# Removal keys and keys stored side by side, one preparation product per head and chunk

### What is the reference?

```python
def step(S, inp):
    r_t, w_t, k_t, v_t, kk_t, a_t = inp
    sa = jnp.einsum('bhvk,bhk->bhv', S, -kk_t)
    S = S * w_t[:, :, None, :] + sa[..., None] * (kk_t * a_t)[:, :, None, :] + v_t[..., None] * k_t[:, :, None, :]
    return S, jnp.einsum('bhvk,bhk->bhv', S, r_t)
S_fin, out = lax.scan(step, wkv0, (tm(rh), tm(wh), tm(kh), tm(vh), tm(kk), tm(ah)))
```

### What does the change do?

In scratch memory B and K become one tensor BK, per channel and chunk 128 numbers: for the first head of a pair B then K, for the second K then B. The input stage writes it with four half-height products per item (K and B, each for channels 0 to 63 and 64 to 127) where there were two of full height, and stores it with one transfer where there were two. The M product takes its stationary operand from inside BK. In the recurrence each head and chunk has one product, 64 rows by 128 stationary columns against 192 moving columns (decay, R, A), where there were two: B against 128 and K against 192. The results land in the same places; the product of B with A, which nothing reads, is formed in addition. The loads of B and K for a block become one.

```diff
--- before.py
+++ after.py
@@ -1502,10 +1502,9 @@
         self.smp, self.pcs = sb("od_smp", [P, 5, KD, DB]), sb("od_pcs", [P, PAIRS, CHUNKS])
         self.w = sb("od_w", [P, 2, KD, AW])
         self.big = sb("od_big", [P, BIG])
-        blocks = lambda ap, n: ap.rearrange("p (n a b t) -> p n a b t", n=n, a=QP, b=QP)
         one = QP * QP * CL
 
-        self.B, self.K = blocks(self.big[:, 0:2 * one], 2), blocks(self.big[:, 2 * one:4 * one], 2)
+        self.BK = self.big[:, 0:4 * one].rearrange("p (m a b n) -> p m a b n", m=2, a=QP, b=QP)
         self.DRA = self.big[:, 4 * one:13 * one].rearrange("p (m i a b t) -> p m i a b t", m=DEEP, i=3, a=QP, b=QP)
         self.KB = self.w[:, 1].rearrange("p k n -> p (k n)").rearrange("p (m a b h t) -> p m a b h t", m=2, a=QP, b=QP, h=2)
 
@@ -1523,6 +1522,12 @@
     def by_channel(self, g, name, m):
         gr, qd = divmod(m, QUADS)
         return g[name].rearrange("(p q) t -> q p t", q=P)[:, gr * QP:(gr + 1) * QP, qd * QP * CL:(qd + 1) * QP * CL].rearrange("q p (c t) -> q p c t", t=CL)
+
+    def keys(self, g, m):
+
+        gr, qd = divmod(m, QUADS)
+        of = g["BK"].rearrange("(p q) c n -> q p c n", q=P)[:, gr * QP:(gr + 1) * QP, qd * QP:(qd + 1) * QP]
+        return self.BK[:, m % 2].rearrange("q a b n -> q a (b n)"), of.rearrange("q p c n -> q p (c n)")
 
     def decays(self, nc, m):
         gr, qd = divmod(m, QUADS)
@@ -1555,7 +1560,9 @@
 
         one = lambda at: big[:, at * N:(at + 1) * N]
         two = lambda at: big[:, at * N:(at + 2) * N].rearrange("p (s n) -> p s n", s=2)
-        r_sb, k_sb, ex, em, A, R, B, K, Mst = (two(2 * i) for i in range(9))
+        r_sb, k_sb, ex, em, A, R = (two(2 * i) for i in range(6))
+        BK = big[:, 12 * N:16 * N].rearrange("p (s c x t) -> p s c x t", s=2, x=2, t=CL)
+        Mst = two(16)
         cs, ep, sq, nrm, kkn, tk, b_ = (one(18 + i) for i in range(7))
         prod = two(25)
         ea = big[:, EA_AT:EA_AT + 6 * N].rearrange("p (s i n) -> p s i n", s=3, i=2)
@@ -1689,10 +1696,10 @@
                     sp.dma_start(rows_of("R"), R[:, y % 2, 0:n]).then_inc(r_out[y % 2], 16)
                     sp.wait_ge(A_d, y + 1)
                     sp.dma_start(rows_of("A"), A[:, y % 2, 0:n]).then_inc(o_out[y % 2], 16)
-                    sp.wait_ge(K_d, y + 1)
-                    sp.dma_start(rows_of("K"), K[:, y % 2, 0:n]).then_inc(o_out[y % 2], 16)
-                    sp.wait_ge(B_d, y + 1)
-                    sp.dma_start(rows_of("B"), B[:, y % 2, 0:n]).then_inc(o_out[y % 2], 16)
+                    sp.wait_ge(K_d, 2 * y + 2)
+                    sp.wait_ge(B_d, 2 * y + 2)
+                    sp.dma_start(g["BK"][ct * P:(ct + 1) * P, lo // CL:(lo + n) // CL].rearrange("q c n -> q (c n)"),
+                                 BK[:, y % 2, 0:n // CL].rearrange("q c x t -> q (c x t)")).then_inc(o_out[y % 2], 16)
                 if x >= 3:
                     y = x - 3
                     ct, q = item(y)
@@ -1708,7 +1715,7 @@
                     load_vg(0 if x == 21 else 1)
 
             for i in range(2):
-                sp.wait_ge(o_out[i], 48 * ITEMS // 2)
+                sp.wait_ge(o_out[i], 32 * ITEMS // 2)
                 sp.wait_ge(r_out[i], 16 * ITEMS // 2)
                 sp.wait_ge(m_out[i], 16 * ITEMS // 2)
             sp.wait_ge(b_mm, ITEMS)
@@ -1775,8 +1782,7 @@
                 sp.wait_ge(Dt_d, 2)
                 sp.wait_ge(D_out, 160)
                 for m in range(2):
-                    for name, buf in (("B", sh.B), ("K", sh.K)):
-                        sp.dma_start(buf[:, m], sh.by_channel(g, name, m)).then_inc(first_in, 16)
+                    sp.dma_start(*sh.keys(g, m)).then_inc(first_in, 16)
 
             def load_first_reads():
 
@@ -1841,7 +1847,7 @@
             sp.wait_ge(shift_out, 32 + 16 * 8)
             sp.wait_ge(T_out, 64)
             sp.wait_ge(none_out, 32)
-            sp.wait_ge(first_in, 16 * 6)
+            sp.wait_ge(first_in, 16 * 4)
             sp.wait_ge(first_d, 1)
             for i in range(2):
                 sp.wait_ge(g_out[i], 32 * 8)
@@ -1956,12 +1962,12 @@
                 if z >= 0:
                     q = item(z)[1]
                     pe.wait_ge(A_d, z + 1)
-                    pe.wait_ge(B_d, z + 1)
+                    pe.wait_ge(B_d, 2 * z + 2)
                     pe.wait_ge(M_ev, z) if z else pe.wait_ge(lo_ev, 2 * ITEMS)
                     for k in range(PROMPT[q] // CL):
                         cc = slice(k * CL, (k + 1) * CL)
                         for h in range(2):
-                            last = nc.tensor.matmul(ps_M[half(h), cc], B[half(h), z % 2, cc], A[half(h), z % 2, cc], start=True, stop=True)
+                            last = nc.tensor.matmul(ps_M[half(h), cc], BK[half(h), z % 2, k, h], A[half(h), z % 2, cc], start=True, stop=True)
                     last.then_inc(m_mm, 1)
                     pe.wait_ge(prod_d, z + 1)
                     sel = same.rearrange("p (h d) -> p h d", h=2)[:, :, 0]
@@ -2049,8 +2055,8 @@
                         act.wait_ge(pc_d, x)
                     nc.scalar.activation(ep[:, 0:n], cs[:, 0:n], ACT.Exp, scale=DECAY).then_inc(ep_d, 1)
                     if x >= 2:
-                        act.wait_ge(B_d, x - 1)
-                        act.wait_ge(K_d, x - 1)
+                        act.wait_ge(B_d, 2 * (x - 1))
+                        act.wait_ge(K_d, 2 * (x - 1))
                     nc.scalar.activation(em[:, p, 0:n], cs[:, 0:n], ACT.Exp, scale=-DECAY).then_inc(em_d, 1)
                     act.wait_ge(csx_d, x + 1)
                     nc.scalar.activation(ex[:, p, 0:n], ex[:, p, 0:n], ACT.Exp, scale=DECAY).then_inc(ex_d, 1)
@@ -2166,7 +2172,7 @@
                     step(nc.gpsimd.tensor_tensor(tk[:, 0:wd], k_sb[:, y % 2, 0:wd], tk[:, 0:wd], ALU.mult), k2_d, y + 1)
                     pool.wait_ge(kkn_d, y + 1)
                     if y:
-                        pool.wait_ge(B_d, y)
+                        pool.wait_ge(B_d, 2 * y)
                     step(nc.gpsimd.tensor_tensor(b_[:, 0:wd], kkn[:, 0:wd], ea[:, y % 3, 1, 0:wd], ALU.mult), b_d, y + 1)
                     if q == 2:
                         s = slice(PROMPT[2], PIECES[2][1])
@@ -2267,12 +2273,17 @@
                     dve.wait_ge(ex_d, y + 1)
                     if y >= 2:
                         dve.wait_ge(m_mm, y - 1)
-                        dve.wait_ge(o_out[p], 48 * (y // 2))
+                        dve.wait_ge(o_out[p], 32 * (y // 2))
                     step(nc.vector.scalar_tensor_tensor(A[:, p, 0:n], kkn[:, 0:n], -1.0, ex[:, p, 0:n], ALU.mult, ALU.mult), A_d, y + 1)
                     dve.wait_ge(k2_d, y + 1)
-                    step(nc.vector.tensor_tensor(K[:, p, 0:n], tk[:, 0:n], em[:, p, 0:n], ALU.mult), K_d, y + 1)
+                    by_chunk = lambda ap: ap.rearrange("q (c t) -> q c t", t=CL)
+                    for h in range(2):
+                        nc.vector.tensor_tensor(BK[half(h), p, 0:n // CL, 1 - h], by_chunk(tk[half(h), 0:n]), by_chunk(em[half(h), p, 0:n]), ALU.mult).then_inc(K_d, 1)
+                    dve.wait_ge(K_d, 2 * y + 2)
                     dve.wait_ge(b_d, y + 1)
-                    step(nc.vector.tensor_tensor(B[:, p, 0:n], b_[:, 0:n], em[:, p, 0:n], ALU.mult), B_d, y + 1)
+                    for h in range(2):
+                        nc.vector.tensor_tensor(BK[half(h), p, 0:n // CL, h], by_chunk(b_[half(h), 0:n]), by_chunk(em[half(h), p, 0:n]), ALU.mult).then_inc(B_d, 1)
+                    dve.wait_ge(B_d, 2 * y + 2)
                     if y >= 2:
                         dve.wait_ge(b_mm, y - 1)
                     step(nc.vector.scalar_tensor_tensor(prod[:, p, 0:n], r_sb[:, p, 0:n], rk, tk[:, 0:n], ALU.mult, ALU.mult), prod_d, y + 1)
@@ -2331,7 +2342,7 @@
     with ExitStack() as c:
         sb = lambda n, s, d=F32: c.enter_context(nc.sbuf_tensor(f"wk_{n}", s, d))
         sem = phase_semaphores(nc, c, "wk_")
-        eye, mb, pcs, DRA, Bt, Kt, KB = sh.eye, sh.mb, sh.pcs, sh.DRA, sh.B, sh.K, sh.KB
+        eye, mb, pcs, DRA, BK, KB = sh.eye, sh.mb, sh.pcs, sh.DRA, sh.BK, sh.KB
 
         n_t = DEEP * QP * QP * CL
         Tt = sh.low[:, 0:n_t].rearrange("p (m a b t) -> p m a b t", m=DEEP, a=QP, b=QP)
@@ -2380,8 +2391,7 @@
 
             def load_bk(m):
                 sp.wait_ge(i_mm, SETS * (m - 1))
-                for name, buf in (("B", Bt), ("K", Kt)):
-                    sp.dma_start(buf[:, m % 2], sh.by_channel(g, name, m)).then_inc(bk_in[m % 2], 16)
+                sp.dma_start(*sh.keys(g, m)).then_inc(bk_in[m % 2], 16)
 
             def load_ra(m):
                 if m >= DEEP:
@@ -2462,7 +2472,7 @@
                 m, p, k0 = place(j)
                 if j % SETS == 0:
                     if m >= 2:
-                        pe.wait_ge(bk_in[m % 2], 32 * (m // 2))
+                        pe.wait_ge(bk_in[m % 2], 16 * (m // 2))
                     if m:
```

(6 more changed lines are left out.)

### Where does the old version spend its time?

The page is one execution under the profiler, slowest core; times in us unless marked ns, Lnnn a source line. Parts: engine busy times, 40 slices in busy tenths (PEclk is TensorE's granted clock), DMA queues, the critical chain, the costliest instruction groups (busy, mean ns, idle before and its releaser), DMA issues. The chain is left out here.

```text
span 1996.4 us, 30821 instructions
## 1 busy us (share of the span) xinstructions
PE 1774.1 (89%) x11790; PEld 1047.0 (52%) x11790; DVE 1230.0 (62%) x2301; ACT 588.2 (29%) x1179; POOL 403.9 (20%) x385
## 2 busy tenths in 40 slices
PE   8999899999979998999489999998799777784967
PEld 4644554444446775565346666644344466662433
DVE  2034688888927665754786767758634336472388
ACT  0000560001125551211665555542121124341100
POOL 0101200001225551110003333310034302233030
PEclk9999999999979998988789999999899888897988
DMA  8414521231123205310553454553567476757402
GB/s 282 123 38 133 191 89 39 79 122 38 38 85 103 106 17 197 112 69 25 103 191 117 122 151 135 155 147 61 137 178 202 107 188 170 189 123 217 145 21 86
DMA packets 274063, 241.03 MB, mean 121 GB/s; under 512 B 131212, under 2 KB 227852, under 8 KB 273660
## 3 DMA queue, kind: packets, MB, share of 16 engines
q1 hardware_dynamic: 270660, 230.11, 39.6%
q0 software_dynamic: 3264, 9.02, 1.2%
HBM read 156.98 MB, written 86.63 MB: 122 GB/s over the span
## 5 line engine op out<-in xcount | busy, mean ns | idle before, releaser
L634 DVE TENSOR_SCALAR_CACHE_REDUCE ix_flags<-low,ix_cand 128x384 bf16<-128x384 f32 (+1 forms) x186 | 163.7, 942 | 12.2 <-DVE ix_cand L651 12.0
L276 PE MATMUL ei_ps<-ev_w,ev_xT 128*128 128x512 f32 x384 | 167.3, 598 | 4.0 <-DMA ev_w<-in_e_w_in 4.0
L551 PE MATMUL ix_ps<-ev_w,ev_xT 128*128 128x512 f32 x384 | 165.6, 593 | 0.0
L1118 PE MATMUL go_psm<-go_w,qT 128*128 128x512 f32 x256 | 121.0, 633 | 4.7 <-DVE low L1267 4.4
L276 PEld LDWEIGHTS ei_ps<-ev_w,ev_xT 128*128 128x128 f32 x384 | 73.3, 192 | 95.8 <-issue 95.7
L1918 PE MATMUL ri_ps<-od_w,low 128*128 128x512 f32 x256 | 115.4, 611 | 7.3 <-ACT od_big L2122 6.1
L551 PEld LDWEIGHTS ix_ps<-ev_w,ev_xT 128*128 128x128 f32 x384 | 72.7, 190 | 91.0 <-issue 91.0
L1893 PE MATMUL ri_ps<-low,od_w 128*128 128x384 f32 (+1 forms) x384 | 116.8, 458 | 0.0
L1893 PE MATMUL ri_ps<-ri_xm,od_w 128*128 128x384 f32 (+1 forms) x384 | 115.0, 453 | 0.0
L1918 PE MATMUL ri_ps<-od_w,ri_xm 128*128 128x512 f32 x256 | 113.6, 598 | 0.0
L551 PE MATMUL ix_ps<-low,ev_xT 128*128 128x512 f32 x256 | 110.3, 593 | 0.0
(11 more groups left out here) (366 smaller groups left out, 3311.1 us busy)
## 6 DMA issues: line engine op xcount, KB each, us to landing
ev_w<-in_e_w_in SPq DMA_DIRECT2D x6, 2048.0 KB, 10.8
scratch_h<-ix_qiT SPq DMA_DIRECT2D x40, 256.0 KB
kz<-in_x_prompt SPq DMA_DIRECT2D x16, 512.0 KB, 5.2
od_w<-in_c_w_in SPq DMA_DIRECT2D x16, 512.0 KB
od_w<-in_c_w_in SPq DMA_DIRECT2D x4, 2048.0 KB, 9.8
scratch_h<-ei_stage POOLq DMA_DIRECT2D x24, 256.0 KB, 2.3
ev_w<-scratch_h SPq DMA_DIRECT2D x3, 2048.0 KB, 19.0
go_uvg<-scratch_h SPq DMA_DIRECT2D x8, 768.0 KB, 5.6
```

Source lines behind the costliest of these rows:

```text
L276: last = nc.tensor.matmul(ps[n % NB][0:rows(t), 0:cw], xT[:, kd, t * P:t * P + rows(t)], rhs, start=(kd == 0), stop=(kd == KD - 1))
L551: last = nc.tensor.matmul(ps[n % NB][:], xT[:, kd, t * P:(t + 1) * P], w_rest[s][:, kd], start=(kd == 0), stop=(kd == KD - 1))
L634: link(nc.vector.tensor_scalar(flags[:, at:at + x.shape[1]], x, s, 0.0, op, ALU.add, accum_out=cnt[:, j:j + 1]), wait=j == NTOP - 1)
L1118: last = nc.tensor.matmul(ps_m[k][0:m, cs], srcT[:, k, kd, 0:m], w[hf][:, kd - 4 * hf, cs], start=(kd == 0), stop=(kd == KD - 1))
```

### How fast was the old version?

| | |
|---|---|
| median of three runs (range) | 1989.1 us (1988.44 to 1989.3) |
| profiled execution, span | 1996.4 us |
| TensorE matmul busy | 1774.1 us (89%) |
| TensorE weight load busy | 1047.0 us (52%) |
| VectorE busy | 1230.0 us (62%) |
| ScalarE busy | 588.2 us (29%) |
| GpSimd busy | 403.9 us (20%) |
| loop over the 24 items | about 1031 to 1323 us of the span |
| recurrence | about 1588 to 1806 us of the span |

### What was expected?

The prediction took VectorE's round, as long as TensorE's nearly full occupation, to leave the input stage no room. From 1989.1 us it added 10 there and took off 3 in the recurrence: 1996 us, range 1984 to 2007.

### Faster or slower?

The edit cost 0.65% of the run time.

The changed kernel took 2009.07 us (median of six runs, 1998.94 to 2013.52), the kernel before 1990.8 us in the same comparison (1988.44 to 1997.13): a ratio of 1.0065 with a 95% interval of 1.0045 to 1.0084, slower by 13 us. In a later comparison, with eight runs of the changed kernel, the ratio was 1.0054 (1.0035 to 1.0074).

What follows compares the result with a forecast made beforehand.

Steps and rivals of the forecast that it cites:

- the loss in the input stage: Input stage: second half-height products of K and B lengthen VectorE's full round and delay the inversion behind it, +10 us.
- the gain in the recurrence: Recurrence: merged preparation products save 1.5 us and fewer, longer transfers another 1.5 us, 3 us together.
- A half costs what a whole does, 1.1 us per item.: Input stage, VectorE: each half-height product takes 0.56 us for 384 columns like a whole, so 1.1 us more per item.
- 12 us are left after VectorE's waits for R's store, and 2 of them meet TensorE's slack, so +10 us.: Input stage: 1.5 us left per group of three items, 12 us over eight groups, 2 us absorbed by TensorE's slack.
- A lead of 2 us at one landmark: Input stage: TensorE reached one item's M product 2.15 us after that item's B was finished.
- The merging gives 1.5 us, since the array's quarters already run side by side.: Recurrence: the merged product still streams 192 columns, so it saves only 0.05 us per hop, 1.5 us in all.
- Fewer and longer transfers give 1.5 us.: Recurrence: one store and one load fewer, in packets twice as long, take 1.5 us from the transfers' waits.
- The strongest way to the other side: Waits for R's store hide the halves; halved instructions save 0.3 us in some 29 hops: about 1980 us; chance of faster 0.2.

Runs made afterwards that it cites:

- a second pair: The kernel with whole K and B products and swapped stores, with two preparation products per head and chunk against the same with the merged product: ratios 1.0011 and 0.9994.

### Why was the prediction right on the whole, and which terms were mis-sized?

I had forecast 1996 us (1984 to 2007), slower. The change made the kernel slower by a ratio of 1.0065 (1.0045 to 1.0084): 1990.8 us before and 2009.1 us after by medians, 13 us by the ratio, where I had forecast 7 us. On the 1989.1 us from which the forecast started, that ratio gives 2002 us, inside the range; the median of 2009.1 us is above it. The mechanism of the slowdown was the forecast one, VectorE's longer round. Of the terms the loss in the input stage was half as large again as forecast (15.5 us for 10), and the gain in the recurrence, forecast at 3 us, seems larger too (7.2 us in one pair of traces), but came by another way than forecast. These two misses lean against each other; as far as they cancel in the total, that is luck.

**The main cause.** The kernel is slower because K and B are formed in two halves of 64 partitions each, in VectorE's round of the input stage, which had no room. A half of B took 508 ns, a whole 514. The products cost 24.2 us more, TensorE's idle time ahead of the products that need B went from 11.9 to 27.5 us, and the item loop from 303.3 to 318.8 us. With the halves put into the kernel before and nothing else changed, the loop took 317.8 us and the kernel was slower by a ratio of 1.0060 (1.0039 to 1.0082). With whole products and the order swapped by the store instead, the loop took 306.6 us and the kernel 1993.3 us, where the changed one took 2006.3 us beside it.

**"A half costs what a whole does, 1.1 us per item."** Right: 24.2 us over 24 items is 1.01 us.

**"12 us are left after VectorE's waits for R's store, and 2 of them meet TensorE's slack, so +10 us."** This is the term that was too small; it was an estimate without a trace to show it. The waits did take a part: R's wait fell from 70.1 to 57.1 us. But 15.5 us were left, and nothing was swallowed by slack: with K alone in halves the loop was 7.5 us longer, half the price for half the work. A lead of 2 us at one landmark is spent once, and the end of the loop waits for VectorE's last item in any case; I had taken it off a loss that is read at the end.

**"The merging gives 1.5 us, since the array's quarters already run side by side."** That the merged product would make a hop hardly shorter was right, and even too kind: an undisturbed hop went from 4.77 to 4.98 us. With A taken out of the merged product it went back to 4.77 us, so the 0.2 us hang on the columns streamed, most likely on B's additional 64. That the merging is therefore worth little was wrong. Putting two products back made the kernel 4.4 us slower by ratios (1.0076 against 1.0054), and 3.4 us in a second pair (1.0011 against 0.9994), each uncertain by some 3 us. I had looked at the hops without disturbance and not asked what disturbed the others. There TensorE stops in the middle of groups of products that have no wait in them, for up to 4.3 us before the change. Such stops that end about 3 us after the start of a 16 KB packet of instructions summed 25 to 32 us in five traces with two products, and 9 to 15 us in four with the merged one. Counted along TensorE's instructions, 54 of the 56 stops in the traces with two products, and all 27 in those with the merged one, lie at the same place modulo 256, the size of a packet, and none of the other stops does. So TensorE waits there for its next instructions, and merging cuts them from 256 to 224 per hop.

By the Trainium skill, "Runtime: NRT & Kernel Launch", section "Instruction fetch mechanics", engines stream their code in blocks of 16 KB, 256 instructions, and crossing a block is "mostly hidden". The trace agrees on the block (1024 records fewer, 33 packets became 29, stops 256 instructions or a multiple apart) and shows the crossing hidden only in part: at 9 of 33 places before the change it cost over 1.5 us. A stop is long where the packet started late: 5.6 us in the median after TensorE had entered the block before, against 1.6 us at places without a stop. What makes a packet start late is not settled. The number of instructions alone does not: with tiny products added to the merged kernel, which brought it back to 256 per hop but made the hops longer (5.56 and 6.02 us), 7.1 and 4.8 us of stops were left. The load of the transfers may have a part: with 8 of 34 MB less to load, 21.3 us in one trace where 30.5 had been. That a faster rate of instructions leaves less room for a late packet fits all the traces, but no run separated the rate from the shape.

**"Fewer and longer transfers give 1.5 us."** Not shown. With two products in both, the recurrence took 208.5 and 210.1 us with the joint layout, and 213.9, 210.0 and 212.7 us with separate arrays, but these are few traces with a spread of 4 us. The timed runs lean the other way: with halves and two products in both, the ratio was 1.0076 with the joint layout and 1.0060 with separate arrays, 3 us slower, not clear of the noise.

How much the recurrence as a whole gave back is known only roughly. One pair of traces says 7.2 us in place of the 3 us forecast. The halves alone were as slow as the whole change, though (1.0060 and 1.0054), which by itself would leave 1 us, uncertain by some 3.

The strongest way to the other side had been a gain of 0.3 us per hop with the halves hidden. Both of its conditions failed: the halves were not hidden, and the gain did not lie in the hop.

### What carries over to other kernels?

When a layout for one engine asks that another write it in pieces of half the partitions, count each piece as a whole instruction and look at that engine's round first; a transfer that is made anyway can do the rearrangement, here for some 3 us at most where the halves cost 15. A lead at one landmark is not slack for a loss in every round. In stretches with some 50 TensorE instructions per us, look for stops in the middle of groups, count at which instruction each ends, and see whether they lie a multiple of 256 apart: fewer instructions can pay there although each hop gets no shorter.

### What did the runs show of the hardware that I had not expected?

- TensorE ran out of instructions in the middle of groups, where one packet of 256 ended and the next had not come: for 1.6 to 4.6 us at a time (once 7.0) and some 28 us in all, at 256 instructions per 4.77 us hop with the transfers 66% to 69% busy.
- What the forecast had only assumed holds: an elementwise product on 64 partitions took VectorE as long as one on 128, 508 and 514 ns in the mean.
- Small products of 64 x 64 put between those of 64 x 128 took the undisturbed hop to 6.02 us, the same number in the shape 64 x 128 to 5.56 us; without them it was 4.98 us. The Trainium skill, "TensorEngine Tiling (Array Packing)", section "Key Properties", states that a change of the tiling mode drains the array. The 0.46 us per hop of two sets agree with such a cost; the traces do not show what they consist of.
- Padding with almost no work was dear in itself: 16 more matmul records with their loads per hop cost 5.56 - 4.98 = 0.58 us each hop, and the mean granted clock of the recurrence was 0.73, where it was 0.90 to 0.93 in the merged kernels without padding and with full products. At the lower of the two clock levels the undisturbed hop took 9.35 us.
- Two traces of the same recurrence differed by 4 us (213.9 and 210.0 us). The stops fell at different places in them and summed 27.3 and 24.7 us.
